# Second query projection: six tiles in place of eight, rotary rows placed by transfers inside SBUF

## What was changed

The query projection has six tiles in three loads. The first load gives the 32 rotary rows of all heads (two tiles of four heads), the second the plain rows of heads 0 to 3, the third those of heads 4 to 7, two heads to a tile. ScalarE copies the rotary tiles to `rope` in SBUF, and GpSimd issues three transfers for each head, 24 in all, that put the rows and their swapped copy into `o_q`. ScalarE copies the plain rows there. Squares and table multiplication then read `o_q` instead of PSUM, for four heads at a time. On PE the sums and the spread of the first four heads come one `O_CU` load later, the third query load stays ahead of the gate products, and nothing is left between these and the key tiles. Several semaphores are merged. The diff, cut:

```diff
-O_UQ, O_CU = (104, 105, 110, 111), (106, 107, 108, 109)
-N_LOADS = 188
+O_UQ, O_CU = (104, 105, 110), (106, 107, 108, 109)
+N_LOADS = 187
+    rope = at("rope", [P, 2, S], F32, R + 40 * K)
 ...  GpSimd (the doubling of weight columns, uq_swap, is gone)
+        for h in range(HEADS):
+            r, to = 32 * (h % 4), 64 * (1 - h % 2)
+            pool.wait_ge(rope_copied, h // 4 + 1)
+            for d, a, n in ((0, 0, 32), (32, 16, 16), (48, 0, 16)):
+                pool.dma_start(o_q[to + d:to + d + n, h, :], rope[r + a:r + a + n, h // 4, :]
+                               ).then_inc(rope_placed[h // 4], 16)
 ...  ScalarE
+        def rope_copy():
+            act.wait_ge(load_used, O_UQ[0] + 1)
             for i in range(2):
-                h = 2 * j + i
+                act.activation(rope[:, i, :], ps[:, 4 + i, :], ACT.Copy).then_inc(rope_copied, 1)
+        def q_split(r):
+            act.wait_ge(load_used, O_UQ[1 + r] + 1)
+            for h in range(4 * r, 4 * r + 4):
+                a = 64 * (h % 2)
+                act.activation(o_q[a:a + 64, h, :], ps[a:a + 64, 6 + h // 2 % 2, :], ACT.Copy).then_inc(oq_split, 1)
+        def q_squares(r):
+            act.wait_ge(rope_placed[r], 16 * 12)
+            for h in range(4 * r, 4 * r + 4):
+                act.wait_ge(oq_split, h + 1)
 ...
-                act.activation(q_sq(h), ps[:, b0 + i, :], ACT.Square).then_inc(oq_squared, 1)
+                act.activation(q_sq(h), o_q[:, h, :], ACT.Square).then_inc(oq_squared, 1)
-        q_squares(0, 4)
+        rope_copy()
         through(104)
-        q_squares(1, 6)
+        q_split(0)
         through(105)
 ...  (squares of v_c)
         through(106)
-        rms(M_OQ, ps[:, 4, :], 1)
+        q_squares(0)
+        through(107)
 ...  (scale of v_c)
-        through(107)
+        rms(M_OQ, ps[:, 4, :], 1)
+        through(108)
         gelu_table()
         through(109)
 ...  (gelu of u_c)
-        q_squares(2, 4)
+        q_split(1)
         through(110)
+        act.wait_ge(u_ready, 4)
         rms_table()
-        q_squares(3, 6)
+        q_squares(1)
 ...  VectorE
-        q_tiles(0, 4)
-        through(104)
-        q_tiles(1, 6)
         through(106)
-        rms(M_OQ, ps[:, 4, :], 1)
+        q_tiles(0)
+        through(107)
 ...  (scale of v_c, v_c normed)
-        through(107)
+        rms(M_OQ, ps[:, 4, :], 1)
+        through(108)
         q_scale(0, (4, 5, 6, 7))
-        through(108)
 ...  (u_c scaled)
         through(109)
-        q_tiles(2, 4)
         through(110)
 ...  (gates)
         yc_gate(0)
         yc_gate(1)
-        q_tiles(3, 6)
+        q_tiles(1)
         yc_gate(2)
         yc_gate(3)
 ...  PE
         cu_load(0)
+        cu_load(1)
+        pe.wait_ge(rope_copied, 1)
         q_sums(0, 4)
-        cu_load(1)
+        cu_load(2)
         spread(M_OQ, (4, 5, 6, 7))
-        cu_load(2)
         cu_load(3)
-        pe.wait_ge(oq_scaled, 2)
-        q_load(2, 4)
+        pe.wait_ge(oq_scaled, 4)
+        q_load(2, 6)
 ...  (gate products)
-        pe.wait_ge(oq_scaled, 4)
-        q_load(3, 6)
         def key_tiles(half):
 ...
-            pe.wait_ge(oq_turned, 6 + 2 * half)
+            pe.wait_ge(oq_split, 8)
```

More of the change, by code:

```diff
@@ L44 @@
 E_Q, E_KV, E_AIN, E_AC, E_AB, E_OUT = 0, 4, 6, 10, 14, 18
-FFN_IN = (26, 122)
-FFN_OUT = (70, 166)
-O_CQ, O_CKV, O_CV, O_UKV, O_OUT = 92, 96, 100, 112, 114
-O_UQ, O_CU = (104, 105, 110, 111), (106, 107, 108, 109)
-N_LOADS = 188
+FFN_IN = (26, 121)
+FFN_OUT = (70, 165)
+O_CQ, O_CKV, O_CV, O_UKV, O_OUT = 92, 96, 100, 111, 113
+O_UQ, O_CU = (104, 105, 110), (106, 107, 108, 109)
+N_LOADS = 187
 (M_MIX0, M_EQ, M_EK, M_EB, M_EA, M_FFN0, M_MIX1, M_CQ, M_CKV, M_KR, M_OQ, M_OK, M_OC, M_OD,
@@ L248, in program @@
     sums_ready = sem("sums_ready")
-    rs_first = sem("rs_first")
     rs_square = sem("rs_square")
@@ L274, in program @@
     a_sink_exp = sem("a_sink_exp")
-    a_denominator = sem("a_denominator")
     a_inverse = sem("a_inverse")
@@ L301, in program @@
     tok_square = sem("tok_square")
-    tok_step = sem("tok_step")
     tok_scale = sem("tok_scale")
@@ L320, in program @@
     kr_columns = sem("kr_columns")
-    uq_columns = sem("uq_columns")
+    rope_copied = sem("rope_copied")
+    rope_placed = [sem(f"rope_placed{i}") for i in range(2)]
+    oq_split = sem("oq_split")
     spatial_turned = sem("spatial_turned")
@@ L326, in program @@
     cv_square = sem("cv_square")
-    cv_step = sem("cv_step")
     cv_scale = sem("cv_scale")
@@ L492, in _ @@
             free(n)
[L493 to L498, removed]
+            src = o_w_uq[0].rearrange("(k p) (h c) -> p k h c", p=P, c=96)
+            heads, c = ((slice(0, 8), slice(64, 96)), (slice(0, 4), slice(0, 64)), (slice(4, 8), slice(0, 64)))[j]
+            for k in range(3):
+                dst = raw[:, n % 2, 256 * k:256 * k + 256].rearrange("p (h c) -> p h c", h=8 if j == 0 else 4)
+                sp.dma_start(dst, src[:, k, heads, c]).then_inc(raw_landed[n % 2], 16)
         for j in range(2):
@@ L587, in _ @@
             ins.then_inc(kr_columns, 1)
[L588 to L599, removed]
+        for h in range(HEADS):
[4 more added lines that the diff above has]
+                               ).then_inc(rope_placed[h // 4], 16)
         pool.wait_ge(kr_rotated, 1)
-        pool.wait_ge(uq_columns, 2)
         for n, h in enumerate((0, 2, 4, 6, 1, 3, 5, 7)):
@@ L608, in _ @@
         pool.wait_ge(kr_copied, HEADS)
-        uq_swap(2)
-        uq_swap(3)
         scale_silus(1)
@@ L657, in hi @@
                 act.wait_ge(kr_columns, n - O_CKV + 1)
-            if n in O_UQ:
-                act.wait_ge(uq_columns, O_UQ.index(n) + 1)
             pairs = list(zip(ordered(n, w_hi[:, s, :], None), ordered(n, None, raw[:, n % 2, :])))
@@ L706, in rms @@
             act.activation(y0_of(m), src, ACT.Abs_reciprocal_sqrt, bias=eps_col[:, :], scale=1.0 / n
-                           ).then_inc(rs_first, 1)
+                           ).then_inc(rs_square, 1)
             if m >= 2 and used_before(m - 2):
                 act.wait_ge(rs_used, used_before(m - 2))
-            act.wait_ge(rs_first, m + 1)
+            act.wait_ge(rs_square, 2 * m + 1)
             act.activation(rs_of(m), y0_of(m), ACT.Square, scale=float((0.5 / n) ** 0.5)
@@ L910, in _ @@
         through(O_CV + 3)
-        act.wait_ge(tok_scale, 1)
+        act.wait_ge(tok_scale, 2)
         act.wait_ge(load_used, O_CV + 4)
@@ L914, in _ @@
             act.activation(v_c[:, t, :], ps[:, t, :], ACT.Gelu_apprx_tanh, scale=tiny[:, 6, t:t + 1]).then_inc(cv_ready, 1)
-        def q_squares(j, b0):
-            act.wait_ge(load_used, O_UQ[j] + 1)
+        def rope_copy():
+            act.wait_ge(load_used, O_UQ[0] + 1)
             for i in range(2):
-                h = 2 * j + i
+                act.activation(rope[:, i, :], ps[:, 4 + i, :], ACT.Copy).then_inc(rope_copied, 1)
[8 more added lines that the diff above has]
+                act.wait_ge(oq_split, h + 1)
                 if h >= 4:
@@ L1035, in _ @@
                 act.activation(yc_hi[:, h - 1, :], yc[:, h - 1, :], ACT.Copy).then_inc(yc_hi_ready, 1)
-            if h == 2:
-                through(111)
             if h == 6:
                 rms_table()
-                through(112)
-        through(113)
+                through(111)
+        through(112)
         o_out(3)
@@ L1124, in rms_step @@
         def rms_step(m, src, n):
-            dve.wait_ge(rs_square, m + 1)
+            dve.wait_ge(rs_square, 2 * m + 2)
             STT(out=rs_of(m), in0=src, scalar=n * EPS, in1=rs_of(m), op0=ALU.add, op1=ALU.mult).then_inc(rs_step, 1)
@@ L1228, in e_prob @@
             dve.wait_ge(a_sink_exp, i + 1)
-            TT(tiny[:, o + 5, :], tiny[:, o + 3, :], tiny[:, o + 4, :], ALU.add).then_inc(a_denominator, 1)
-            dve.wait_ge(a_denominator, i + 1)
+            TT(tiny[:, o + 5, :], tiny[:, o + 3, :], tiny[:, o + 4, :], ALU.add).then_inc(a_inverse, 1)
+            dve.wait_ge(a_inverse, 2 * i + 1)
             dve.reciprocal(tiny[:, o + 6, :], tiny[:, o + 5, :]).then_inc(a_inverse, 1)
-            dve.wait_ge(a_inverse, i + 1)
+            dve.wait_ge(a_inverse, 2 * i + 2)
             for h in range(HEADS):
@@ L1385, in _ @@
         STT(out=tiny[:, 5, 0:4], in0=ps[:, 5, 0:4], scalar=D * EPS, in1=tiny[:, 5, 0:4], op0=ALU.add, op1=ALU.mult
-            ).then_inc(tok_step, 1)
-        dve.wait_ge(tok_step, 1)
+            ).then_inc(tok_scale, 1)
+        dve.wait_ge(tok_scale, 1)
         STT(out=tiny[:, 6, 0:4], in0=tiny[:, 5, 0:4], scalar=1.5, in1=tiny[:, 0, 0:4], op0=ALU.subtract, op1=ALU.mult,
@@ L1417, in _, with q_tiles @@
         through(O_CV + 3)
-        def q_tiles(j, b0):
-            for i in range(2):
-                h = 2 * j + i
+        def q_tiles(r):
+            for h in range(4 * r, 4 * r + 4):
                 dve.wait_ge(oq_squared, h + 1)
                 tab = TAB_ODD if h % 2 else TAB_EVEN
```

(20 more changed lines are left out.)

## What the kernel has to compute

```python
def latent_attention(cq, ckv, kr, q_a_gain, kv_a_gain, w_uq, w_ukv, q_gain, k_gain):
    b, s = cq.shape[:2]
    q = (rmsnorm(cq, q_a_gain) @ w_uq).reshape(b, s, MLA_HEADS, NOPE_DIM + ROPE_DIM)   # 8 heads, 64 + 32
    kv = (rmsnorm(ckv, kv_a_gain) @ w_ukv).reshape(b, s, MLA_HEADS, NOPE_DIM + V_DIM)
    ...
    q_nope = rmsnorm(q[..., :NOPE_DIM], q_gain[:NOPE_DIM])
    q_rope = rmsnorm(q[..., NOPE_DIM:], q_gain[NOPE_DIM:])
    ...
    q_rope = apply_rope(q_rope, cos[:, None, :], sin[:, None, :])   # x1*cos - x2*sin, x2*cos + x1*sin
    ...
```

## Baseline

| | before |
|---|---|
| median of three runs | 1123.37 us (1123.29 to 1123.92) |
| profiled execution, its own time | 1123.86 us |
| profiled execution, span | 1122.1 us |
| PE busy | 1110.1 us, 99% of the span |
| VectorE (DVE) busy | 565.6 us, 50% |
| ScalarE (ACT) busy | 421.5 us, 38% |
| GpSimd (POOL) busy | 89.7 us, 8% |
| granted clock of PE | 0.9 or more of full speed in every slice |

### Its profile

The page is one execution under the profiler, slowest core; times in us unless marked ns, Lnnn a source line. Parts: engine busy times, 40 slices in busy tenths (PEclk is TensorE's granted clock), DMA queues, the critical chain, the costliest instruction groups (busy, mean ns, idle before and its releaser), DMA issues.

```text
span 1122.1 us, 13585 instructions
## 1 busy us (share of the span) xinstructions
PE 1110.1 (99%) x5067; PEld 892.3 (80%) x5067; DVE 565.6 (50%) x786; ACT 421.5 (38%) x659; POOL 89.7 (8%) x136
## 2 busy tenths in 40 slices
PE   8999999999999999999999999999999999999998
PEld 7777678888888888888887765688888888888887
DVE  6678886433433443242465588666433443343321
ACT  5546445423332322131345567544323332332210
POOL 6000000001100100000112000000100100110000
PEclk9999999999999999999999999999999999999999
DMA  6512214333233323332233210223333333327431
GB/s 194 197 57 75 70 48 128 94 96 102 83 112 93 93 94 99 102 99 84 64 107 86 78 39 1 75 94 95 93 112 94 93 93 93 97 91 168 112 122 48
DMA packets 100600, 105.98 MB, mean 94 GB/s; under 512 B 26187, under 2 KB 77072, under 8 KB 100432
## 3 DMA queue, kind: packets, MB, share of 16 engines
q1 hardware_dynamic: 82848, 103.04, 29.7%
q10 hardware_dynamic: 16656, 2.10, 1.1%
q0 software_dynamic: 1056, 0.30, 0.1%
HBM read 101.23 MB, written 2.10 MB: 92 GB/s over the span
## 4 chain that ended last, share of the span: by engine, by line
PE 94%; DVE 4%; ACT 1%; issue 0%; ACTq 0%; DVEq 0%
PE ps L1625 30%; PE ps L1627 29%; PE ps L1626 29%; PE ps L1658 1%; PE ps L2037 1%; PE ps L2065 1%; DVE e_pT L1242 1%; DVE tiny L1520 0%; PE ps L2052 0%; DVE w_lo L1073 0%; PE ps L1761 0%; PE ps L1691 0%; DVE e_sc L1234 0%; DVE o_k L1451 0%; DVE acc L1247 0%; DVE o_p L1529 0%
## 5 line engine op out<-in xcount | busy, mean ns | idle before, releaser
L1073 DVE TENSOR_TENSOR w_lo<-raw,w_hi 128x1024 fp32r<-128x1024 f32 (+2 forms) x194 | 226.8, 1175 | 420.1 <-ACT w_hi L662 417.3
L662 ACT ACTIVATE w_hi<-raw 128x1024 fp32r<-128x1024 f32 (+2 forms) x194 | 196.0, 1016 | 469.0 <-PE ps L1627 443.0
L1625 PE MATMUL ps<-h_hi,w_hi 128*128 128x512 f32 x928 | 366.2, 395 | 2.2 <-DVE w_lo L1073 1.1
L1627 PE MATMUL ps<-h_hi,w_lo 128*128 128x512 f32 x928 | 361.7, 390 | 0.0
L1626 PE MATMUL ps<-h_lo,w_hi 128*128 128x512 f32 x928 | 361.5, 390 | 0.0
L1625 PEld LDWEIGHTS ps<-h_hi,w_hi 128*128 128x128 f32 x928 | 174.4, 188 | 44.1 <-issue 6.7
L1626 PEld LDWEIGHTS ps<-h_lo,w_hi 128*128 128x128 f32 x928 | 174.3, 188 | 37.2 <-issue 1.7
L1627 PEld LDWEIGHTS ps<-h_hi,w_lo 128*128 128x128 f32 x928 | 174.3, 188 | 36.2
L567 POOL TENSOR_TENSOR ffn_t<-ffn_t,row_scale 128x512 f32<-128x512 f32 x40 | 50.9, 1292 | 703.0 <-ACT ffn_t L840 703.0
L1627 PE MATMUL ps<-act_hi,w_lo 128*128 (+1 forms) x176 | 68.5, 389 | 0.0
L1625 PE MATMUL ps<-w_hi,act_hi 128*128 128x512 f32 x176 | 68.5, 389 | 0.0
(11 more groups left out here) (271 smaller groups left out, 1153.6 us busy)
## 6 DMA issues: line engine op xcount, KB each, us to landing
raw<-in_w_ffn_in SPq DMA_DIRECT2D x88, 512.0 KB, 3.5
raw<-in_w_ffn_out SPq DMA_DIRECT2D x44, 512.0 KB, 3.7
raw<-in_e_w_in SPq DMA_DIRECT2D x18, 512.0 KB, 3.8
raw<-in_o_w_in SPq DMA_DIRECT2D x8, 512.0 KB, 3.6
raw<-in_o_w_out SPq DMA_DIRECT2D x8, 512.0 KB, 3.5
x_tok<-in_x SPq DMA_DIRECT2D x4, 512.0 KB, 3.8
raw<-in_e_w_out SPq DMA_DIRECT2D x8, 256.0 KB, 3.8
raw<-in_e_w_out SPq DMA_DIRECT2D x4, 512.0 KB, 4.3
```

Of the source, the lines that this page charges most:

```text
L662: ins = act.activation(dst, src, ACT.Copy)
L1073: ins = TT(dst, src, high, ALU.subtract)
L1625: MM(dst, st_hi, mv_hi, start=start, stop=False)
L1627: return MM(dst, st_lo, mv_hi, start=False, stop=stop)
```

## Timing with the edit

| | before | after |
|---|---|---|
| median | 1123.68 us (1123.29 to 1123.99, 6 runs) | 1128.01 us (1126.83 to 1128.80, 6 runs) |
| profiled execution, its own time | 1123.86 us | 1128.37 us |
| profiled execution, span | 1122.1 us | 1126.6 us |
| PE busy | 1110.1 us, 5067 matmuls | 1108.5 us, 5049 matmuls |

A forecast was written before the change was run, and what follows sets the result against it. The prediction took PE to bound this stage, issuing matmuls almost without a gap. Its terms, -4.1 + 4.0 + 1.0 + 0.5 - 0.5, summed to +0.9 us, giving 1124.3 us, range 1120.3 to 1128.5.

The forecast's parts named there:

- main step: Before the second query sums: PE waits some 4 us in place of computing, so the removed 4.1 us is nearly all given back.
- One projection of 4.1 us leaves: Between gate products and key tiles: PE loses the last query projection, 18 products; the whole possible gain, -4.1 us.
- The vector engine's four query tiles, instead of two: Before the second query sums: tiles of 0.7 us each end at 655.5, PE waits some 4 us; +4.0 us.
- The scalar engine's half-tile copies delay a weight split: Ahead of the gates: four half-tile copies come before the last weight split, which the vector engine awaits; +1.0 us.
- First half, where the transfers of the rotary rows land: First query sums: twelve transfers there at 623.5, squares and tiles end near 628, PE waits about 0.5 us.
- In the attention one weight split less: Attention after this stage: one weight split fewer is left, worth up to 1 us, counted as -0.5 us.
- late transfers with PE waiting in both halves: Both halves of the query stage: the case given for slower by more than the forecast; range up to 1128.5 us.
- The strongest way to the other side: Before the second sums: vector chain has more slack than counted, wait 1 us instead of 4, time 1120.5 us.

## Looking back

### Why the prediction was too low in size, and right in its main step

The main cause of the slowdown of 4.3 us: taking 18 matmuls out of the tensor engine (PE) removed 4.08 us of work that ran while it would have waited anyway for the vector engine, and after the wait uncovered by this, 4.86 us, its granted clock stood at half, which cost another 2.26 us. With 18 matmuls of no use put back into the gap, the kernel took 1126.1 us instead of 1128.0, at full clock, and the sums behind the gap started no later. The sums here are the matmuls that add up the squares of the query tiles; the spread, behind them, copies the scales made from the sums to all rows. The traces are 4.45 us apart there: 1.33 us up to the end of the gate products (the first half), 0.86 from there to the second sums, and 2.26 from these to their spread.

Point by point, as the prediction put it (1124.3 us, +0.9 us of the 1123.4 known then; measured 1128.0, +4.3):

- **One projection of 4.1 us leaves, and this is the whole possible gain.** Right: 18 products less, started 0.227 us apart.
- **The vector engine's four query tiles, instead of two, end where the sums began before, and PE waits some 4 us.** Right: tiles of 2.73 us behind the gates and two multiplications, and an idle time of 4.86 us in the trace, with the next term in it.
- **The scalar engine's half-tile copies delay a weight split and the split delays the gates: 1 us.** Right: the removal, the wait and this term together were forecast as +0.9 us and measured as +0.86, between the end of the gate products and the second sums. The split starts at 650.00 and the gates behind it at 651.14, where in the kernel before the split was done before the gate products ended. With the split put behind the query tiles the sums started 0.95 us earlier.
- **First half, where the transfers of the rotary rows land and PE waits 0.5 us for the first sums.** Too small: 1.33 us. The transfers (24 issues in 11.7 us, landing 2.6 us after issue in the median) were ready: the squares began at 623.98 without idle time, where the prediction had the first twelve there at 623.5. What was left out is that GpSimd's eight copies now come behind the transfers and run beside the vector engine, which reads its query tiles from SBUF now: 3.44 us instead of 2.73 for four of them, 0.51 us instead of 0.17 for a small step. With the copies ahead of the transfers 1.0 us of the 1.33 was gone. The Trainium skill, SBUF — State Buffer, section "SBUF: two separate sides", says that the vector engine and GpSimd share a pair of ports, and that an instruction of the first with two inputs in SBUF and one of the second that reads SBUF keep each other out. The trace agrees: both engines took longer side by side, GpSimd 6.78 us for its eight copies instead of 5.63.
- **In the attention one weight split less, worth up to 1 us and counted as 0.5 us back.** Missed: nothing came back, and no row had shown this term. Kernel before and after are 4.45 us apart at its start and 4.47 at its end.
- **The step that failed: the sum has no term for what follows the wait.** It took the wait of PE as a loss of that time alone and went on at the pace of the rows before. In the trace the granted clock is 0.50 from 658 to 663 us, the lower of its two levels (1.2 GHz), with matmuls 0.43 us apart instead of 0.23; the four sums and the first eight of the twelve key products lie in this stretch. Between sums and spread 4.06 us became 6.32. That is 2.26 of the 3.4 us by which the forecast fell short; 0.83 are the first half and 0.5 the attention; these make 3.6, as the traces have it (4.45 less 0.9). The Trainium skill, TensorE: Matmul & The Clock Gate, section "What's actually happening", says that the clock is gated by how busy the array has lately been and describes two states, a full and a half rate. The trace agrees, with 1.00 before the idle time and 0.50 behind it.

The measured time lies inside the range of 1120.3 to 1128.5 us, 0.5 us from its upper end, and that is partly luck. The range was open upwards for late transfers with PE waiting in both halves, and they weren't late; nothing in it stood for the clock or for GpSimd's copies. The outcome, slower by over 0.2%, had been given 0.35, less than the 0.48 for a change within 0.2%.

The strongest way to the other side, a vector chain with slack and a wait of 1 us instead of 4, didn't come: as the program waits, the chain had none. (Its time of 1120.5 us doesn't follow from the sum either: 3 us less than 1124.3 are 1121.3.) The sums read only squares that ended 4.3 us before they started, and waited for the query tiles by a semaphore; what a wait for the squares would give, no run shows.

With GpSimd's copies ahead of the transfers, the weight split behind the query tiles and the gap filled, all three at once, the kernel took 1125.2 us, still 1.2 over the kernel before: 0.35 us are left in front of the second sums, and 0.7 because the weight split now stands in the vector engine's way to the scales that the spread needs.

### What to carry to other kernels

Before work is taken from the busiest engine, look at what the next thing it waits for would then be, and when that is ready: work that ran in the shadow of another engine's chain is worth nothing, even on an engine that is busy for 99% of the span. Where the removal opens a gap of some microseconds on the tensor engine, price the half clock behind it too, and fill the gap with work that is needed anyway, or leave the old work there. Check too whether the wait is for data that the next instruction reads, or for a semaphore that could be an earlier one. Look also at what an engine's later instructions are shifted into: 24 transfers in front of eight copies moved these beside the vector engine.

### What the runs showed of the hardware that wasn't expected

- A single idle time of PE of 4.86 us was followed by about 5 us at a granted clock of 0.50, and cost 2.26 us beyond itself. After 3.91 us the clock fell too, in the profiled execution for a shorter part (0.79 on average from 658 to 663 us); over the whole kernel five of eight executions had the same mean clock, 0.997, as after the longer wait. With an idle time of 0.78 us it stayed at 1.00.
- Added PE work was free of charge and even of profit: with 18 products of no use put into the gap the kernel took 1.9 us less.
- Four vector instructions of 128x512 with both large inputs in SBUF took 2.73 us alone and 3.44 us beside copies of GpSimd, and GpSimd's eight copies 6.78 us beside them against 5.63 us alone. Steps on 128x4 elements went from 0.17 to 0.36 us (one tensor input) and 0.51 us (two).
- Transfers inside SBUF of 32 and 64 KB, issued by GpSimd each 0.49 us, landed 2.6 us after issue in the median and 3.9 at most.
